# A two-layer attention and mixture-of-experts kernel: the second pair's expert loads wait until TensorE is inside its branch

### What does this kernel compute?

```python
def moe_ffn(u, w_router, router_bias, w_gate, w_up, w_down, ws_gate, ws_up, ws_down):
    scores = sigmoid(u @ w_router)                    # 256 tokens x 64 experts
    ...                                               # 4 of 8 groups, then the top 8 experts of each token
    gates = ...                                       # weights of the chosen experts, else 0
    h = (silu(einsum('sd,edf->sef', us, w_gate))      # w_gate, w_up: 64 x 1024 x 256
         * einsum('sd,edf->sef', us, w_up)) * gs[..., None]
    routed = einsum('sef,efd->sd', h, w_down)         # w_down: 64 x 256 x 1024
    shared = (silu(u @ ws_gate) * (u @ ws_up)) @ ws_down
    return routed + shared
```

### Which lines change?

A new semaphore `branched` is raised by TensorE as the first instruction of either arm of its branch, once a layer. The sync engine waits for it between the issue of the first and the second pair of experts, so the second pair, the single expert that goes to `ring`, and the layer norm's rows, which follow in program order, are issued after it.

```diff
+        branched = sem("branched")
...
                 sp.wait_ge(y_done, 4 * (l + 1))
                 load_pair(l, 0, 0)
+                sp.wait_ge(branched, l + 1)
                 load_pair(l, 1, 2)
                 load_item((l, "expert", E - 2))
                 load_item((l, "ln", 1))
...
                 pe.wait_ge(flag_ready, l + 1)
                 crowded = pe.value_load(flag[0:1, 0:1], min_val=0, max_val=1)
                 with pe.If(crowded > 0):
+                    pe.sem_inc(branched, 1)
                     all_tokens(l)
                 with pe.Else():
+                    pe.sem_inc(branched, 1)
                     compact(l)
```

### Where does the old version spend its time?

One profiled execution on the slowest core, in us unless ns is written; L12 is line 12 of the kernel. 1 busy time (PEld: TensorE's weight loads), 2 busy tenths in 40 slices (PEclk: granted clock), 3 DMA queues, 4 the chain that ended last, 5 costly groups with the idle time before them and its releaser, 6 DMA issues.

```text
span 1722.1 us, 22332 instructions
## 1 busy us (share of the span) xinstructions
PE 1647.3 (96%) x8296; PEld 991.3 (58%) x8296; DVE 751.5 (44%) x1956; ACT 398.6 (23%) x963; POOL 107.7 (6%) x171
## 2 busy tenths in 40 slices
PE   3999999989999999999989999999899999999995
PEld 3866888664444444444476678886444444444442
DVE  5465666343333333333264436644433333333335
ACT  1455320021111111111135542101111111111110
POOL 0122110020000000000011211002000000000001
PEclk9999999999999999999989999999899999999998
DMA  9664667379999999999566426754999999999980
GB/s 362 250 214 153 240 243 274 129 315 410 421 422 422 422 421 422 421 423 421 207 223 234 148 99 240 258 188 189 401 421 422 422 422 421 422 422 422 422 371 24
DMA packets 127824, 549.61 MB, mean 319 GB/s; under 512 B 7568, under 2 KB 14352, under 8 KB 78608
## 3 DMA queue, kind: packets, MB, share of 16 engines
q1 hardware_dynamic: 102720, 499.14, 72.1%
q10 hardware_dynamic: 24464, 47.52, 7.7%
q0 software_dynamic: 576, 2.10, 0.3%
HBM read 547.69 MB, written 1.05 MB: 319 GB/s over the span
## 4 chain that ended last, share of the span: by engine, by line
PE 92%; DVE 4%; DMA 1%; issue 1%; ACT 1%; ACTq 0%; POOL 0%; SPq 0%; DVEq 0%; POOLq 0%
PE pb L603 38%; PE pb L961 26%; PE pb L997 13%; PE pb L984 7%; DMA ring<-in_ada_w 1%; PE pb L741 1%; PE pb L752 1%; PE pb L651 1%; PE pb L883 1%; PE pb L974 1%; PE pb L972 1%; PE pb L768 1%; PE pb L619 1%; PE pb L648 1%; DVE acc L1322 0%
## 5 line engine op out<-in xcount | busy, mean ns | idle before, releaser
L961 PE MATMUL pb<-experts,ring 128*64 128x512 f32 x2016 | 450.4, 592 | 0.9 <-DVE ring L1677 0.9
L603 PE MATMUL pb<-uT,ring 128*128 128x256 f32 x1408 | 320.3, 381 | 0.0
L961 PEld LDWEIGHTS pb<-experts,ring 128*64 128x64 f32 x2016 | 147.6, 137 | 282.6 <-issue 282.6
L603 PEld LDWEIGHTS pb<-uT,ring 128*128 128x128 f32 x1408 | 264.9, 190 | 40.3 <-issue 3.2
L997 PE MATMUL pb<-experts,ring 128*64 128x512 f32 x1008 | 233.8, 598 | 0.9 <-ACT ring L1066 0.9
L1686 DVE TENSOR_TENSOR ring<-ring,pb 128x256 f32<-128x256 f32 x64 | 26.9, 421 | 373.1 <-ACT ring L1192 373.1
L1704 DVE SCALAR_TENSOR_TENSOR y_half<-pb,gate_of,y_half 128x512 fp32r<-128x512 f32 x128 | 96.0, 750 | 182.2 <-ACT y_half L1202 182.2
L603 PEld LDWEIGHTS pb<-choose,u_half 128*128 128x128 f32 x1024 | 130.1, 196 | 62.7 <-issue 62.7
L603 PE MATMUL pb<-choose,u_half 128*128 128x256 f32 x1024 | 142.8, 294 | 13.3 <-issue 13.3
L1202 ACT ACTIVATE y_half<-pb,gate_of 128x512 fp32r<-128x512 f32 x128 | 88.0, 688 | 277.5 <-PE pb L997 277.5
L997 PEld LDWEIGHTS pb<-experts,ring 128*64 128x64 f32 x1008 | 67.7, 136 | 128.8 <-issue 127.4
(11 more groups left out here) (170 smaller groups left out, 1350.1 us busy)
## 6 DMA issues: line engine op xcount, KB each, us to landing
experts<-in_w_gate SPq DMA_DIRECT2D x62, 2048.0 KB, 11.5
experts<-in_w_up SPq DMA_DIRECT2D x62, 2048.0 KB, 16.0
experts<-in_w_down SPq DMA_DIRECT2D x62, 2048.0 KB, 13.7
ring<-in_w_in SPq DMA_DIRECT2D x26, 2048.0 KB, 10.3
experts<-in_ada_w ACTq DMA_DIRECT2D x20, 2048.0 KB, 10.1
ring<-in_ada_w SPq DMA_DIRECT2D x8, 1024.0 KB, 12.9
ring<-in_w_br_b SPq DMA_DIRECT2D x4, 1024.0 KB, 7.4
ring<-in_w_br_c SPq DMA_DIRECT2D x4, 1024.0 KB, 13.0
```

The source lines that it names most:

```text
L603: ins = mm(dst, lhs(k), rhs(k), start=(k == 0), stop=(k == n - 1))
L961: ins = mm(pb[64 * e:64 * e + 64, 2, :], xg[:, k % HALF_K, o:o + CAP], expert(l, slot, e, last)[:, 0:2, k * F:(k + 1) * F], start=(k == 0) ...
```

### How long did it take before?

| what | value |
|---|---|
| median of the runs | 1723.47 us |
| profiled execution: time, span | 1723.95 us, 1722.1 us |
| TensorE busy (matmul) | 1647.3 us, 96% of the span |
| VectorE busy | 751.5 us, 44% |
| ScalarE busy | 398.6 us, 23% |
| granted TensorE clock, mean | 0.987 |
| queue of the sync engine's loads | 499.14 MB, 72.1% of the 16 DMA engines |
| instruction queues (q8, q14) | 0.86 MB, 0.2% |
| chain that ended last, TensorE's share | 92% |

### What happened to the run time?

Run time stayed within half a per cent, up by 0.45%.

The changed kernel takes 1731.55 us (median of 5 runs, 1731.21 to 1732.43), against 1723.47 us for the kernel before. The ratio is 1.0045, 95% interval 1.0032 to 1.0058: slower by 8.1 us.

The account below looks back on a forecast made before the run. TensorE was taken to set the pace, with the DMA engines full too. Waiting for weights would end the layers about 2.8 and 1.7 us later, sum 4.5 us: 1728 us, range 1721.5 to 1736.

Parts of the forecast that it names:

- What bounds the kernel: Expert stretch: TensorE sets the pace at 14.8 us a pair, with DMA also full at 14.9 us a pair.
- The hole: Weight stream after pair 0: about 8 us of empty DMA, so everything behind lands about 7 us later, in both layers.
- When the semaphore comes: At the branch: flag read at about 374 us, semaphore after the instruction fetch, at 376.5, bytes flowing 2 us later.
- The lead: Shared down weight, the tightest load: landed at 833.6 us, needed at 837.79, so 4.2 us of lead.
- The faster fetch: TensorE's 6.67 us idle before the first gather: a quiet DMA saves perhaps 3 to 4 us in each layer.
- The other side: Semaphore seen at 374.5 us, before the long fetch: hole only 5 us, inside the lead, 1722 us; no separate chance given.

### Why was the prediction right, and which terms were too small?

The main cause: holding the second pair leaves the DMA engines empty for about 8 us in each layer (share 0.04 from 369 to 377 us), in front of some 440 us in which they run full at 422 GB/s and TensorE needs 14.8 us a pair, against 14.9 for its bytes. The stream can't catch up. Of the hole about 4 us are covered by the lead of the loads, the time by which they land before they are needed; the rest is lost. The kernel was forecast at 1728 us and took 1731.55, against 1723.47 before: slower, by the mechanism that was forecast, but by 8.1 us where 4.5 were.

Some names used below. The flag is the number by which each engine chooses its branch (373.2 us in the kernel before, 372.2 in the changed one). The gathers are the matmuls behind the branch that collect an expert's tokens; the first `up`, after them, is the first matmul group on a pair's weights. `shared_down`, near a layer's end, needs the shared down weight, the load with the shortest lead. Four kernels show the cause:

| kernel | second pair issued after the flag, us (layers 1, 2) | flag to first `shared_down`, us | median, us |
|---|---|---|---|
| before | already issued | 464.6, 465.5 | 1723.47 |
| held only until the flag | 0.2, 0.2 | 466.7, 465.7 | 1724.77 |
| the change | 4.6, 4.4 | 468.8, 468.8 | 1731.55 |
| held until after the first gathers | 9.2, 9.1 | 473.4, 473.5 | 1740.55 |

A hole of about 4.3 us, near the lead, costs nothing that can be told from noise (held until the flag: 1.0007, interval 0.9998 to 1.0016); beyond it, 9.35 us more of hold cost 9.0 us. (In the first layer of the kernel held until the flag TensorE's own first `up` came 2.1 us later after the flag, which is where its 466.7 comes from; its second layer, 465.7 us against 465.5, is the clean case.) With the same semaphore and wait put behind the second pair's loads the kernel took 1724.22 us, 1.0001 of before, so the wait by itself is free.

The landing of the shared down weight closes the sum. It landed 460.4 and 461.1 us after the flag in the two layers before (4.2 and 4.3 us ahead of its use), and 468.6 and 468.7 us after it in the changed kernel: 8.3 and 7.5 us later. Less the lead that leaves 4.1 and 3.2 us; the layers lost 4.2 and 3.3.

TensorE's clock is a rival that the traces can answer. In the changed kernel it also dipped behind the wait of the third pair (granted 0.91 in 413 to 433 us, that pair's `up` took 8.78 us in place of 7.09). But the DMA engines stayed full in that stretch (1.01, 421 GB/s), and what ends the layer is the landing of the shared down weight, so the dip adds nothing to the sum above.

- **What bounds the kernel.** The forecast said that TensorE sets the pace by a hair and the DMA is full as well. Right: in the changed kernel the pairs follow the stream, 14.92 us apart near the end (`up` of two pairs in turn at 803.71 and 818.63), where they were 14.83 apart.
- **The hole.** It was put at about 8 us, and at 7 after 1 us of pause that the stream had before. This was too small by about a microsecond: packets ran again from 377 us, but at only 135 GB/s until 379, so the bytes of 9.1 us are missing (an estimate from the rates of 369 to 377 and 377 to 379 us, against 422 GB/s), or 8.1 after that pause. The shared down weight landed 8.3 us late. In the second layer, where the pause before was longer (274 and 211 GB/s from 1228 to 1232 us), it landed 7.5 us late, and not about 6.
- **When the semaphore comes.** This term was too small. The forecast had it at 376.5, 3.3 us after the flag; the second pair was issued 4.6 and 4.4 us after it, 1.3 and 1.1 us later. That is the reason for the larger hole, and it accounts for most of the missing loss: 4.2 and 3.3 us were lost in the two layers where 2.8 and 1.7 were forecast, 4.5 in all. The profiled spans differ by 7.3, the medians by 8.1; the 0.8 between them is a difference of executions.
- **The lead.** Read as 4.2 us from the shared down weight, the tightest load of the layer's end. Right: it is the load that TensorE waits for at the end of both layers of the changed kernel, landed 15.2 us after its issue instead of 10.5, with a wait of 0.5 us behind it.
- **The faster fetch.** Forecast at 3 to 4 us saved per layer; TensorE's idle before the first gather fell by 2.5 us (6.67 to 4.18). So the gain was smaller than forecast. The first `up` gained only 1.9 us after the flag (12.00 against 13.88; 2.6 in the second layer), since the first gathers ran 6.37 us in place of 5.75 with more of them at the lower clock. And it was given back at once, as forecast: the third pair waits 2.74 us for its weights. In a changed kernel with 2.95 MB a layer cut from the stream the saving shows through, 1721.25 us or 0.9988 of before, while the same cut in the kernel before gives 0.9999.
- **The other side.** The forecast's strongest rival was a semaphore seen before the long fetch of the branch's instructions: it would have kept the hole to 5 us. It did not come about. The instruction that raises it stands behind the branch and came no sooner than TensorE's next work: the second pair's issue and the first gather are 0.2 us apart (376.77 and 376.95). Moving the same instruction behind the first gathers made the kernel 9.0 us slower still.

That part of the idle is a fetch of instructions that queues among the weights is argued, with this beside it. After the flag one packet of 0.02 MB of the instruction queue q8 ran between 374 and 375 us with the DMA quiet, and not before 377 us with the weights flowing in the kernel before; with the weights let go at the flag it ran between 376 and 377 us. No run shows which engine's instructions the packet carries. The Trainium skill, page "Runtime: NRT & Kernel Launch", section "Instruction fetch mechanics", says that a taken branch whose target is out of the prefetched window forces a DMA fetch before execution goes on; TensorE's idle of 3.8 to 8.6 us at this branch in these runs agrees, though none shows whether the target was out of the window. The Trainium skill, page "DMA: Bandwidth & Descriptors", section "Queues, rings and completion order", says that each DMA engine takes turns between its queues, a packet at a time; the later q8 packet under load agrees, but no run here counts the packets ahead of it.

Left open: what the idle of 4 us that stays in the quiet consists of. The profile of the changed kernel also has 0.8 us more between the layers (343.61 to 344.38 us from the last `down_pair` matmul chain to the second flag); in the kernels with moved waits or cut loads the stretch from the first `shared_down` to the second flag varies as much, from 369.5 to 370.3 us, so it may be no more than the spread of executions.

### What carries over to other kernels?

Where compute and a weight stream are within a per cent of each other, look at the lead, not at the busy shares: subtract the time to landing from the time between issue and use at the tightest load, and compare it with any hole that a wait makes in the stream. Holding bulk loads back so that a small, urgent transfer gets through buys a one-off of a few microseconds and pays with every microsecond of the hole beyond the lead; a faster start of the compute engine also eats lead. If the hold must be, keep the queue filled by what is already issued until the moment comes: with the wait behind the second pair's loads, nothing was lost here, and nothing gained.

### What did the runs show of the hardware?

- The branch costs TensorE 6.67 and 6.58 us of idle in the kernel before, 8.6 and 6.9 us with the weights restarted at the flag, and still 4.18 and 3.98 us with the DMA engines empty. VectorE, which takes the same branch some 3 us after the flag, idles 0.99 us before its first instruction behind it in the first layer, in the kernel before and in the changed one alike.
- With the second pair held only until the flag, four microseconds of quiet ahead of the branch bought nothing: released at 372.18, the weights flowed from 373 us, ahead of the instruction packet between 376 and 377, and TensorE idled 8.6 us. With the DMA engines empty until 377 us the packet ran between 374 and 375, and the idle was 4.18 us.
- After the idle the granted clock is 0.50 (1.2 GHz), also while the first gathers run: from 377 to 382 us in the changed kernel, and from 380.5 to 383 in the kernel before. The shorter idle of 4.18 us did not avert it; the clock had already fallen when the gathers began.
